# Layer norm with two-step means in the convolution mixer, and a wait added to its diagonals

## What was changed

Two things change. In the projection, from c = 1 on, glu(c) comes ahead of the spreading of the queries and of memory_lo, and diagonals(c) waits for u_done c + 1 as well. In the layer norm the mean is taken in two steps. A first mean comes from the sum of chunks 0 to 4 (POOL's sum, times 1/640, in r0), and all six chunks are centred on it; ACT squares these. The sum of the centred chunk 5 over 768 gives the rest of the mean (rb), and the variance is the mean square minus rb squared. PE's memory_chunk(1, 2) stands between the squares of chunks 1 and 2. rb is subtracted later: chunks 0, 1, 2 and 5 on DVE, 3 and 4 on POOL. In full for what the prediction speaks of:

```diff
@@ -195,7 +195,7 @@
 
 
         STEPS_OF = {"norms": ("memory squares", "memory added4", "memory added2", "memory added", "memory sums", "memory root", "memory done")
-                    + tuple("layer " + s for s in ("sums", "mean", "squares", "root")),
+                    + tuple("layer " + s for s in ("first", "sums", "mean", "mean2", "variance", "root")),
                     "sample_values": ("parts0", "sum0", "parts1", "sum1"),
                     "queries": ("sums", "root", "normed", "turned", "gained", "spread"),
                     "sample": ("s", "max", "exp", "pv", "o", "oT", "hi", "lo"),
@@ -605,11 +605,12 @@
                         memory_lo(0, 3)
                     if c == 1:
                         finish_head(1)
+                else:
+                    glu(c)
+                    if c == 1:
                         spread_queries()
                     if 1 <= c <= N_MEM:
                         memory_lo(1, c - 1)
-                else:
-                    glu(c)
                     if c == KC - 1:
 
                         dve.wait_ge(ov_ready, OV["taps", c - 2] + 1)
@@ -628,26 +629,46 @@
                         dve.wait_ge(ev("consts0_in"), 16)
                         taps(c, SHIFTS * STEPS_P[c], 2)
             taps(KC - 1, SHIFTS * STEPS_P[KC - 1] + 2, W)
+
+
+            def center(c, shift):
+                return nc.vector.tensor_tensor(yc[:, c], yc[:, c], shift[:], ALU.subtract)
+            dve.wait_ge(*step("norms", "layer first"))
+            link(nc.vector.tensor_scalar(halves(r0[:]), acc(1), 1.0 / (CH - P), None, ALU.mult))
+            for c in range(KC - 1):
+                center(c, r0).then_inc(lny_done, 1)
             lo_to(C_MEM[1] + 2)
             join_taps(KC - 1)
+            dve.wait_ge(y_done, KC)
             lo_to(C_WO0)
-
-
+            dve.wait_ge(ov_free, len(OV))
+            center(KC - 1, r0).then_inc(lny_done, 1)
+            for hp in range(MP):
+                dve.wait_ge(mo_hi, hp + 1)
+                nc.vector.tensor_tensor(mixL[:, hp], qm[:, hp], mixH[:, hp].bitcast(F32), ALU.subtract).then_inc(mo_lo, 1)
             dve.wait_ge(*step("norms", "layer sums"))
             nc.vector.tensor_scalar(halves(rb[:]), acc(2), 1.0 / CH, None, ALU.mult).then_inc(step("norms", "layer mean")[0], 1)
             dve.wait_ge(*step("norms", "layer mean"))
-            for c in range(KC):
-                nc.vector.tensor_tensor(yc[:, c], yc[:, c], rb[:], ALU.subtract).then_inc(lny_done, 1)
+            dve.wait_ge(ysq_done, KC)
+            center(0, rb)
             lo_to(C_WO0 + 1)
-            for hp in range(MP):
-                dve.wait_ge(mo_hi, hp + 1)
-                nc.vector.tensor_tensor(mixL[:, hp], qm[:, hp], mixH[:, hp].bitcast(F32), ALU.subtract).then_inc(mo_lo, 1)
+            dve.wait_ge(ysq_used, KC)
+            dve.wait_ge(*step("norms", "layer mean2"))
+            nc.vector.scalar_tensor_tensor(out=halves(r0[:]), in0=acc(0), scalar=1.0 / CH, in1=halves(tmp[:, 0]),
+                                           op0=ALU.mult, op1=ALU.subtract).then_inc(step("norms", "layer variance")[0], 1)
+            center(1, rb)
             dve.wait_ge(*step("norms", "layer root"))
-            link(nc.vector.reciprocal(rb[:], rb[:]))
+            link(nc.vector.reciprocal(r0[:], r0[:]))
+            center(2, rb)
+            dve.wait_ge(*step("norms", "layer root"))
             for c in range(KC + 1):
+                if c in (3, 4):
+                    dve.wait_ge(y_summed, KC - 2 + c - 2)
                 if c < KC:
-                    nc.vector.scalar_tensor_tensor(out=yc[:, c], in0=yc[:, c], scalar=vec[:, V_LNG + c:V_LNG + c + 1], in1=rb[:],
+                    nc.vector.scalar_tensor_tensor(out=yc[:, c], in0=yc[:, c], scalar=vec[:, V_LNG + c:V_LNG + c + 1], in1=r0[:],
                                                    op0=ALU.mult, op1=ALU.mult).then_inc(lny_done, 1)
+                if c == 1:
+                    link(center(KC - 1, rb))
                 if c:
                     dve.wait_ge(mixf_done, c)
                     nc.vector.tensor_tensor(mixL[:, MP + c - 1], yc[:, c - 1], mixH[:, MP + c - 1].bitcast(F32),
@@ -1190,23 +1211,30 @@
                 last = nc.scalar.activation(shifted[(KC - 1) % 2][0:LANES, g, :], u_all[LANES * g:LANES * g + LANES, KC - 1, 0:UCOLS], ACT.Copy)
             last.then_inc(ev("first_shift"), 1)
             hi_to(C_MEM[1] + 2)
-            sample_y(KC - 1)
-
-
-            hi_to(C_WO0)
-
-            act.wait_ge(w_used, C_MEM[1] + 3)
-            act.wait_ge(ov_free, len(OV))
-            for hp in range(MP):
-                nc.scalar.activation(mixH[:, hp], qm[:, hp], ACT.Copy).then_inc(mo_hi, 1)
-            hi_to(C_WO0 + 1)
-            for c in range(KC):
+
+
+            def y_square(c):
                 act.wait_ge(lny_done, c + 1)
                 if c >= 2:
                     act.wait_ge(ysq_used, c - 1)
                 nc.scalar.activation(sq[:, c % 2], yc[:, c], ACT.Square).then_inc(ysq_done, 1)
-            act.wait_ge(*step("norms", "layer squares"))
-            nc.scalar.activation(halves(rb[:]), acc(2), ACT.Sqrt, bias=eps, scale=1.0 / CH).then_inc(step("norms", "layer root")[0], 1)
+            y_square(0)
+            y_square(1)
+            hi_to(C_WO0)
+            sample_y(KC - 1)
+            y_square(2)
+            y_square(3)
+            act.wait_ge(w_used, C_MEM[1] + 3)
+            for hp in range(MP):
+                nc.scalar.activation(mixH[:, hp], qm[:, hp], ACT.Copy).then_inc(mo_hi, 1)
+            hi_to(C_WO0 + 1)
+            y_square(4)
+            y_square(5)
+            nc.scalar.activation(stat[:, 62:63], stat[:, 63:64], ACT.Sqrt)
+            act.wait_ge(*step("norms", "layer mean"))
+            nc.scalar.activation(tmp[:, 0], rb[:], ACT.Square).then_inc(step("norms", "layer mean2")[0], 1)
+            act.wait_ge(*step("norms", "layer variance"))
+            nc.scalar.activation(r0[:], r0[:], ACT.Sqrt, bias=eps).then_inc(step("norms", "layer root")[0], 1)
             for c in range(KC):
                 act.wait_ge(lny_done, KC + c + 1)
                 if c == 0:
@@ -1654,21 +1682,24 @@
             pe.wait_ge(tv_free, len(ENTRIES))
             memory_chunk(1, 0)
             memory_chunk(1, 1)
+            pe.wait_ge(u_done, KC)
+            pe.wait_ge(y_summed, KC - 2)
+            for h in range(2):
+                mm = nc.tensor.matmul(ps[:, 2 + h, 0:HT], ones, rb[:, h * HT:(h + 1) * HT], start=True, stop=True)
+            mm.then_inc(step("norms", "layer first")[0], 1)
             taps(KC - 1)
-            memory_chunk(1, 2)
-            pe.wait_ge(y_done, KC)
-            pe.wait_ge(ov_free, len(OV))
-            pe.wait_ge(y_summed, KC - 3)
-            for n, src in enumerate((rb[:], yc[:, KC - 2], yc[:, KC - 1])):
-                for h in range(2):
-                    mm = nc.tensor.matmul(ps[:, 4 + h, 0:HT], ones, src[:, h * HT:(h + 1) * HT], start=(n == 0), stop=(n == 2))
-            mm.then_inc(step("norms", "layer sums")[0], 1)
-            pe.wait_ge(*step("norms", "layer mean"))
             for c in range(KC):
+                if c == 4:
+                    pe.wait_ge(lny_done, KC)
+                    for h in range(2):
+                        mm = nc.tensor.matmul(ps[:, 4 + h, 0:HT], ones, yc[:, KC - 1, h * HT:(h + 1) * HT], start=True, stop=True)
+                    mm.then_inc(step("norms", "layer sums")[0], 1)
                 pe.wait_ge(ysq_done, c + 1)
                 for h in range(2):
-                    mm = nc.tensor.matmul(ps[:, 4 + h, 0:HT], ones, sq[:, c % 2, h * HT:(h + 1) * HT], start=(c == 0), stop=(c == KC - 1))
-                mm.then_inc(ysq_used if c < KC - 1 else step("norms", "layer squares")[0], 1)
+                    mm = nc.tensor.matmul(ps[:, h, 0:HT], ones, sq[:, c % 2, h * HT:(h + 1) * HT], start=(c == 0), stop=(c == KC - 1))
+                mm.then_inc(ysq_used, 1)
+                if c == 1:
+                    memory_chunk(1, 2)
             memory_chunk(1, 3)
 
 
@@ -1680,7 +1711,7 @@
                                               start=(n == 0 and i == 0), stop=(n == KD - 1 and i == 2))
                 if n == KD - 1:
                     mm.then_inc(w_used, 1)
-            pe.wait_ge(u_done, KC)
+            pe.wait_ge(*step("norms", "layer root"))
             for j in range(2):
                 pe.wait_ge(lo_done, C_WO0 + j + 1)
                 for n in range(MP):
@@ -2112,6 +2143,7 @@
             def diagonals(c):
                 if c:
                     pool.wait_ge(ov_ready, OV["taps", c - 1] + 1)
+                    pool.wait_ge(u_done, c + 1)
                 nc.gpsimd.tensor_tensor(diag[:], dwR[:, c].rearrange("p g m -> p m g").unsqueeze(3).broadcast_to([P, STEPS, SHIFTS, LANES]),
                                         lanes.unsqueeze(1).unsqueeze(1).broadcast_to([P, STEPS, SHIFTS, LANES]), ALU.mult).then_inc(diag_ready, 1)
 
@@ -2146,15 +2178,18 @@
```

(7 more changed lines are left out.)

## What the kernel has to compute

```python
u = z[..., :768] * sigmoid(z[..., 768:1536])            # gated values
y = depthwise_conv(concat(history, u), dw, width=31) + dw_b
mu = mean(y, axis=-1)
xc = y - mu
y = silu(xc * rsqrt(mean(xc * xc, axis=-1) + 1e-6) * ln_g + ln_b)
x = x + concat(y, memory_attention(q)) @ w_out          # then an FFN
```

## Where the time went without the edit

| | us |
|---|---|
| Median of 3 runs (lowest to highest) | 910.97 (908.38 to 911.5) |
| The profiled execution | 912.21 |
| Its span, first to last instruction of the slowest core (core 6) | 910.4 |
| Spans of cores 0 to 3 | 902.4, 903.2, 903.1, 897.6 |
| Spans of cores 4 to 7 | 900.8, 907.1, 910.4, 904.1 |
| PE busy on core 6 | 867.5 (95%) |
| DVE, ACT, POOL busy on core 6 | 557.3, 370.5, 91.1 |

### Its profile

How to read it: one execution, slowest core, us unless ns; L and a number is a source line. 1 busy time by engine, 2 the same in 40 slices (tenths; PEclk the granted TensorE clock), 3 DMA queues, 4 the chain that set the end, 5 groups by cost and what they waited for, 6 DMA issues and landing times.

```text
span 910.4 us, 15730 instructions; the slowest of 8 cores (897.6 to 910.4 us)
## 1 busy us (share of the span) xinstructions
PE 867.5 (95%) x6733; PEld 742.3 (82%) x6733; DVE 557.3 (61%) x722; ACT 370.5 (41%) x554; POOL 91.1 (10%) x97
## 2 busy tenths in 40 slices
PE   4998999989999999999999999999999998889998
PEld 4986767669999999999999999999878754445554
DVE  5988767667654444444444443534547876489987
ACT  5453332256432222222222222322555223388775
POOL 0600002200000000000000000000332060000000
PEclk9899999999999999999999999999999997799999
DMA  8544432632322333233332233222679276389992
GB/s 265 159 121 120 135 104 65 131 87 83 126 90 89 89 89 92 92 94 94 93 94 86 83 91 101 74 90 98 221 255 307 69 239 225 139 270 316 343 320 104
DMA packets 38733, 130.74 MB, mean 144 GB/s; under 512 B 6736, under 2 KB 6928, under 8 KB 38408
## 3 DMA queue, kind: packets, MB, share of 16 engines
q1 hardware_dynamic: 34264, 111.61, 39.4%
q0 software_dynamic: 4256, 16.87, 6.2%
q10 hardware_dynamic: 144, 1.25, 0.4%
HBM read 118.45 MB, written 4.75 MB: 135 GB/s over the span
## 4 chain that ended last, share of the span: by engine, by line
PE 73%; DVE 13%; ACT 7%; issue 3%; DMA 2%; SPq 0%; another core or an unknown queue 0%; DVEq 0%; ACTq 0%
PE ps L1465 49%; PE ps L1477 7%; PE ps L1679 4%; DVE wL L459 3%; PE ps L1553 3%; ACT wH L1042 3%; PE ps L1757 2%; DVE rb L763 2%; DMA raw<-w_v 1%; DMA raw<-w_conv 1%; PE ps L1489 1%; PE ps L1914 1%; DVE rb L516 1%; PE ps L1589 1%; PE ps L1891 1%
## 5 line engine op out<-in xcount | busy, mean ns | idle before, releaser
L459 DVE TENSOR_TENSOR wL<-raw,wH 128x1024 fp32r<-128x1024 f32 (+1 forms) x144 | 173.1, 1206 | 147.1 <-ACT wH L1042 142.7
L1042 ACT ACTIVATE wH<-raw 128x1024 fp32r<-128x1024 f32 (+1 forms) x144 | 147.9, 1032 | 169.1 <-PE ps L1465 139.7
L1465 PE MATMUL ps<-aH,wH 128*128 128x260 f32 x992 | 203.0, 286 | 3.7 <-DVE u_all L543 2.6
L1465 PE MATMUL ps<-aH,wL 128*128 128x260 f32 x992 | 200.7, 284 | 0.0
L1465 PE MATMUL ps<-aL,wH 128*128 128x260 f32 x992 | 200.2, 284 | 0.0
L1465 PEld LDWEIGHTS ps<-aH,wH 128*128 128x128 f32 x992 | 154.2, 190 | 8.6 <-DVE u_all L543 3.4
L1465 PEld LDWEIGHTS ps<-aH,wL 128*128 128x128 f32 x992 | 153.7, 190 | 0.0
L1465 PEld LDWEIGHTS ps<-aL,wH 128*128 128x128 f32 x992 | 153.6, 190 | 0.0
L1465 PE MATMUL ps<-gH,wH 128*128 128x260 f32 x352 | 71.0, 283 | 0.0
L1465 PE MATMUL ps<-gH,wL 128*128 128x260 f32 x352 | 70.8, 282 | 0.0
L1465 PE MATMUL ps<-gL,wH 128*128 128x260 f32 x352 | 70.8, 282 | 0.0
(11 more groups left out here) (373 smaller groups left out, 1293.7 us busy)
## 6 DMA issues: line engine op xcount, KB each, us to landing
raw<-w_gu SPq DMA_DIRECT2D x56, 512.0 KB
raw_late<-w_gu SPq DMA_DIRECT2D x32, 512.0 KB, 6.9
raw<-w_dn SPq DMA_DIRECT2D x24, 512.0 KB
raw<-w_out SPq DMA_DIRECT2D x15, 512.0 KB
raw<-w_conv SPq DMA_DIRECT2D x14, 512.0 KB
raw_late<-w_dn SPq DMA_DIRECT2D x14, 512.0 KB, 8.5
shifted<-u_all SPq DMA_DIRECT2D x88, 72.4 KB, 2.0
raw<-w_mem SPq DMA_DIRECT2D x8, 512.0 KB
```

The lines of the kernel that those rows point to most:

```text
L459: nc.vector.tensor_tensor(wL[s][:, 0:size], loaded_at(c)[0], wH[s][:, 0:size].bitcast(F32), ALU.subtract).then_inc(lo_done, 1)
L1042: nc.scalar.activation(wH[s][:, 0:size], source, ACT.Copy).then_inc(hi_done, 1)
L1465: mm = nc.tensor.matmul(ps[:, 2 * slot + h, 0:HT], weights[s][:, w], a[:, k0 + k, h * HT:(h + 1) * HT], start=(first and k == 0 and n == 0 ...
```

## On the chip

Change in run time: -0.43%.

The changed kernel takes 907.01 us (median of 10 runs, 904.95 to 910.04) where the kernel before, run in turn with it, takes 911.00 (median of 10 runs, 908.38 to 913.66). The ratio is 0.9957, with a 95% interval of 0.9937 to 0.9977: 4.0 us, with an interval of 2.1 to 5.7. The forecast was 906.9. The profiled execution took 906.93 us, with a span of 905.1.

The account below looks back on a forecast made before the run. PE was taken to bound the kernel, so only its idle time counts. On core 6, 3.0 us (projection) plus 1.1 (layer norm) make 4.1, from the median 910.97 to 906.9; range 903.3 to 911.0.

Parts of the forecast that it names:

- Part 1: Projection: glu first and diagonals after it remove PE's 2.58 us wait for u_all on core 6, gaining 3.0 us.
- The new wait: Ahead of PE's second scores: PE waits 1.2 us for the first exponential, too short to lose the clock.
- The work that was moved in slots 2 to 4: Projection: memory_lo (0.85 us) moves behind glu, with 0.45 us of slack and the rest held by diagonals anyway; nothing.
- Core 6 stays the slowest: 906.3 against core 1's 903.2: Whole kernel: core 6 still ends last after both gains; core 1 gains nothing in Part 1 and -0.4 in Part 2.
- Rival (b): Projection: Part 1 brings nothing to the core that ends last; 909.9, or 911.4 had it kept its clock; chance 0.27.
- L539's return to 0.70: glu of chunk 1: DVE's L539 goes from 2.17 us to 0.70 as POOL's diagonals no longer hold it.
- Part 2: Layer norm: staged products 2.6 us earlier, at +25.8, behind one 3.8 us wait, less 1.5 of clock: net 1.1 us.
- rival (a): Layer norm: the clock survives the 3.8 us wait, 1.5 us more gained, 905.4; chance 0.17.
- The loss of clock: Staged products: TensorE's clock falls after the 3.8 us wait, costing 1.5 us.
- (d): Full DMA queues: cores come closer together and get less memory bandwidth; slower, 913.7 and up; chance 0.07.
- (c): Layer norm: POOL's centres and DVE's reciprocal hold each other, reciprocal 2.7 us later, time 909.6; chance 0.05.
- (e): Layer norm: moved squares only wait elsewhere, staged products stay at +28.4; 908.0, counted with the forecast (together 0.44).

Follow-up runs that it names:

- e2: Changed kernel with the projection slots and POOL's diagonals put back as before, leaving only the layer norm change; ratio 0.9950 to the kernel before.
- e4: Kernel before with DVE's order alone changed (glu ahead of spreading of queries and memory_lo), no added diagonals' wait; gains 3.2 us (0.6 to 5.7).
- e3: Kernel before with one line added: diagonals(c) also waits for u_done c + 1, DVE's order as before; ratio 1.0028.
- e5: The changed kernel run again unaltered, as the measure for its group; mean core 902.2 us.
- e7: Changed kernel with spread_queries and the first memory_lo moved behind the first maximum of slot 6; mean core 902.2 us.
- e8: e7 plus seven matmuls that nobody reads, filling the wait ahead of the staged products; ratio 0.9918 to the kernel before, mean core 900.5 us.
- e9: Changed kernel with the second centring of chunks 3 and 4 on DVE in place of POOL; mean core 2.3 us slower than the changed kernel.
- e1: Kernel before with glu ahead of the other work and the diagonals' wait, layer norm as before; mean core 1.2 us below the kernel before.
- e6: Changed kernel with seven matmuls that nobody reads added in the wait ahead of the staged products; mean core 901.5 us.

## Looking back

### Why the prediction came out right, and which steps of it did not

**The total**: 906.9 against 907.01. On the cores for which they were worked out the two terms were right in mechanism and near in size, and the local readings bear them out better than the times can. That their sum for core 6 of one execution is also what the slowest core's median lost is in part luck: which core is the slowest changes from run to run, and the mean core gains 2.8 us, not 4.1.

**Part 1, on a late core**: forecast 3.0 on core 6 and 1.4 on core 7. Stretch A gave 3.8 and 1.9 there. The new wait was sized at 1.2 and came out at 0.77. The path from u_all to the second scores was 7.26 instead of 7.54. u_all was done 0.18 us before PE's restart, not 0.54. And PE took 6.31 from the restart to the end of its work (73.53 to 79.84), not 5.85: without a wait ahead of it the first record's start overlaps the scores, which are listed until 74.10. So 7.26 - 0.18 - 6.31 = 0.77. The work that was moved in slots 2 to 4 was put at nothing, and so it is where nothing else changed: A of cores 0 and 1, which had no wait for u_all before, is 100.8 before and 100.7 and 100.6 after.

**The step that failed: "Core 6 stays the slowest: 906.3 against core 1's 903.2".** The forecast takes lateness for a property of the core. It isn't one: the long wait fell on cores 5, 6 and 7 in one execution and on 0, 1 and 4 in another, and the slowest core of the changed kernel is now one, now another. The mean core's A falls by 1.2 us only, and what a late core gets is the removal of an accident of 2 to 4 us, which three of eight cores had in each of the two executions with the old order (before and e2). (Core 1's 903.2 is also its span of before; with the prediction's own loss of 0.4 it would be 903.6.) Rival (b), that the core which ends last gets nothing from part 1, is true of the five cores that had no long wait and untrue of the time: e4, which is nothing but part 1's order, gains 3.2 us (0.6 to 5.7).

**A second step that failed: the diagonals.** I put L539's return to 0.70 down to both halves of part 1 and never weighed them apart. The order does all of it (e4), the wait adds nothing to it that A shows (101.2 without it, 101.0 and 101.2 with it), and by itself it gives no time that can be seen (e3).

**Part 2**: forecast 1.1 net. B was 72.6, 73.6, 72.6 (without its outlier) and 72.3 in the four kernels without part 2, a mean of 72.8. It was 71.4, 71.3 (without its outlier), 72.3 and 71.7 in changed, e5, e2 and e7, a mean of 71.7: 1.1, give or take 0.4. The parts of it: staged products at +25.55 (forecast +25.8), one wait of 3.59 (3.8), clock lost on 31 of the 32 cores of these four (as assumed; rival (a) is out). On the cores that had kept their clock before, where the forecast was a loss of 0.4, B grows by 0.9 on core 1 and 0.35 on core 0 and falls by 0.9 on core 3. The loss of clock is the term that was mis-sized: 0.8 to 1.1 us on 24 of the 31 cores in place of 1.5, and 2.0 to 2.4 on the other seven. A reason can be read off PE in e8, core 3, where the clock is kept:

```profile
195.49 0.51 PE L1711 MATMUL ps<-mixH,wH 128*128 128x260 f32 x2 [0.50 <-DVE mixL L675]
...
204.88 0.39 PE L1711 MATMUL ps<-mixH,wH 128*128 128x260 f32 x1 [0.49 <-DVE xT L690]
```

At full clock PE catches up with DVE 9.4 us later and waits 0.49 us for it. In the changed kernel core 7, the one that kept its clock, has the same wait of 0.49; the seven others don't have it. On core 3 some 4 us at 0.62 cost 4 x 0.38 = 1.5 us, and its projection takes 45.4 us where core 7's takes 44.5. So 1.5 us of slower matmuls cost 0.9 net there. The cores that lose 2.0 us and more stay at the low clock longer.

**What stays open.** By the stretches, part 1 and part 2 give the mean core 1.2 + 1.1 = 2.3 us; its span falls by 2.8 and 2.7 (904.9 to 902.1 and 902.2), with an error of 0.3 to 0.4 on either figure. These agree. How the 4.0 us of the slowest core divide between the parts is open: the ratios give part 1 alone 2.1 us, between a loss of 1.4 and a gain of 5.6, and part 2 alone 4.6 (1.4 to 7.7), where the forecast was 3.0 and 1.1.

**The other rivals.** Nothing points to (d): the cores did come together (last matmul of the projection at 239.6 to 243.5 us, before 240.1 to 248.6), and from there to the end it takes 657 to 666 us, before 656 to 663. The mean of that rest is 661.1 against 660.0, but 659.9 in e5, so the 1 us more is within what two executions of one kernel differ by. (c) fell with e9. (e), that the staged products stay at +28.4, is refuted by +25.55.

### What to carry to other kernels

When two engines' work collides only if they happen to be in step, look at every core and at more than one execution: the price is then paid by whichever core is unlucky, and a late core's time falls by 2 to 4 us when the collision is gone, the mean core's by about 1. Put what the bounding engine waits for ahead of all that nobody waits for; here that alone did what a semaphore between two engines was also meant to do, and the semaphore alone did not. When two waits of 2 us are merged into one of 3.6, part of the gain goes back through TensorE's clock. A few matmuls that nobody reads, put into that wait, kept the clock and made the projection behind it 1.1 us shorter.

### What the runs showed of the hardware

**The clock after a wait.** Between 60 and 250 us of the traces, waits of 1.0 to 1.8 us were followed by the full clock on all cores of all kernels, but for one of 1.84 us (core 6 of e5). After the waits of 2.3 to 2.7 us for the first square it was one or the other, at equal length: five of eight cores fell to the lower level in the kernel before, six in e1, five in e3 and one in e4. After 3.6 us 31 of 32 fell (changed, e2, e5, e7). After 4.8 us (e9) the clock stood at 0.50 for the next 3 us on all eight. With the wait of 3.6 us filled by matmuls on data already there it stayed at 1.00 (e6, all eight cores).

**DVE beside POOL.** L539, with two inputs in SBUF, was held to the end of POOL's diagonals where these had started first (2.38 us in place of 0.70). Where L539 starts first, as on core 4 of the kernel before, POOL is the one that is held, with 2.49 us in place of 1.96:

```profile
73.38 0.70 DVE L539 SCALAR_TENSOR_TENSOR sq<-sq,r 128x520 f32<-128x520 f32 x1 [0.70 <-ACT sq L1105]
73.42 2.49 POOL L2115 TENSOR_TENSOR diag<-cst 128x1024 f32<-128x1024 f32 x1 [9.67 <-PE ps L1559]
```

A tenth of a us decides which engine pays: on core 1 of e2 POOL starts at 76.53 and L539 at 76.63, and L539 takes 2.42 us. Four copies of 64x8 were held likewise (0.70 in e3, where they run ahead of the diagonals, 2.50 in the changed kernel). A reciprocal of 3.40 us and POOL's subtractions beside it held each other by nothing. The Trainium skill (SBUF — State Buffer, "Who interferes with whom") says that a DVE instruction with at most one SBUF input, outside the 2-port modes, does not contend with GpSimd, and that copies can contend. The trace agrees: the reciprocal takes 3.40 us with POOL beside it (changed) and without (e9), and the copies 2.50 against 0.70.
